# A two-layer mixer, dense and expert block on one core: stage orders, the last expert's down product and the place of the slot copy changed

**Profiler page.** The page is one execution under the profiler, slowest core; times in us unless marked ns, Lnnn a source line. Parts: engine busy times, 40 slices in busy tenths (PEclk is TensorE's granted clock), DMA queues, the critical chain, the costliest instruction groups (busy, mean ns, idle before and its releaser), DMA issues.

```text
span 1257.3 us, 17420 instructions
## 1 busy us (share of the span) xinstructions
PE 1225.8 (97%) x7081; PEld 1107.4 (88%) x7081; DVE 936.5 (74%) x678; ACT 788.3 (63%) x628; POOL 9.6 (1%) x14
## 2 busy tenths in 40 slices
PE   7999999999999999999999999999999999999996
PEld 7999999999999988888888888888888888888885
DVE  5555545445564668888888888888888888888885
ACT  5474544343557467767777777667677767676774
POOL 0000000000000000000000000000000000000000
PEclk9999999999999999999999999999999999999998
DMA  9554665553454549999999999999999999999992
GB/s 300 188 175 134 212 213 177 174 196 114 139 180 148 208 166 362 364 350 348 367 342 348 368 352 342 376 349 337 369 355 345 368 351 348 361 354 349 354 358 82
DMA packets 110303, 355.83 MB, mean 283 GB/s; under 512 B 6448, under 2 KB 66224, under 8 KB 102064
## 3 DMA queue, kind: packets, MB, share of 16 engines
q1 hardware_dynamic: 108832, 349.92, 77.5%
q0 software_dynamic: 1424, 5.24, 1.0%
HBM read 352.52 MB, written 2.62 MB: 282 GB/s over the span
## 4 chain that ended last, share of the span: by engine, by line
PE 91%; DVE 3%; ACT 3%; issue 3%; DMA 0%; DVEq 0%; SPq 0%; ACTq 0%
PE ps L1010 86%; PE ps L1318 2%; ACT whi L365 2%; PE ps L1096 1%; DVE wlo L626 1%; PE ps L1331 0%; DVE act_b L917 0%; DMA raw<-in_w_in_dram 0%; PE ps L1248 0%; PE ps L1125 0%; ACT pT L447 0%; PE ps L1157 0%; ACT z L428 0%; DVE xs L912 0%; DVE where L884 0%
## 5 line engine op out<-in xcount | busy, mean ns | idle before, releaser
L626 DVE TENSOR_TENSOR wlo<-raw,whi 128x2816 fp32r<-128x2816 f32 (+1 forms) x246 | 733.1, 2985 | 261.0 <-ACT whi L372 150.8
L365 ACT ACTIVATE whi<-raw 128x2816 fp32r<-128x2816 f32 x195 | 498.1, 2554 | 237.0 <-PE ps L1010 237.0
L1010 PE MATMUL ps<-whi,hThi 128*128 128x468 f32 (+2 forms) x1504 | 430.9, 342 | 4.5 <-ACT z L428 2.5
L1010 PE MATMUL ps<-wlo,hThi 128*128 128x468 f32 (+2 forms) x1504 | 423.8, 337 | 0.0
L1010 PE MATMUL ps<-whi,hTlo 128*128 128x468 f32 (+2 forms) x1504 | 423.7, 337 | 0.0
L1010 PEld LDWEIGHTS ps<-whi,hThi 128*128 128x128 f32 x1504 | 283.3, 191 | 24.4 <-issue 3.1
L1010 PEld LDWEIGHTS ps<-wlo,hThi 128*128 128x128 f32 x1504 | 285.6, 190 | 19.4
L1010 PEld LDWEIGHTS ps<-whi,hTlo 128*128 128x128 f32 x1504 | 285.5, 190 | 19.2
L372 ACT ACTIVATE whi<-raw 128x2048 fp32r<-128x2048 f32 (+1 forms) x51 | 111.1, 2179 | 149.8 <-PE ps L1010 141.3
L1010 PE MATMUL ps<-whi,aThi 128*128 128x512 f32 (+1 forms) x560 | 171.6, 352 | 1.5 <-DVE aTlo L787 1.5
L1010 PE MATMUL ps<-whi,aTlo 128*128 128x512 f32 (+1 forms) x560 | 168.3, 347 | 0.0
(11 more groups left out here) (168 smaller groups left out, 519.3 us busy)
## 6 DMA issues: line engine op xcount, KB each, us to landing
raw<-in_moe_w_gate_dram SPq DMA_DIRECT2D x64, 1408.0 KB, 8.2
raw<-in_moe_w_up_dram SPq DMA_DIRECT2D x64, 1408.0 KB, 8.5
raw<-in_moe_w_down_dram SPq DMA_DIRECT2D x64, 1408.0 KB, 8.3
raw<-in_w_in_dram SPq DMA_DIRECT2D x22, 1024.0 KB, 5.4
raw<-in_dense_w_gate_dram SPq DMA_DIRECT2D x8, 1408.0 KB, 6.1
raw<-in_dense_w_up_dram SPq DMA_DIRECT2D x8, 1408.0 KB, 6.1
raw<-in_dense_w_down_dram SPq DMA_DIRECT2D x8, 1408.0 KB, 6.4
raw<-in_w_out_dram SPq DMA_DIRECT2D x8, 1024.0 KB, 5.3
```

What stands on the lines that cost most here:

```text
L365: nc.scalar.activation(whi[:, s, first_part:], slot[:, first_part:], ACT.Copy).then_inc(hi_ready, 1)
L626: nc.vector.tensor_tensor(wlo[:, s, start:width], slot[:, start:width], whi[:, s, start:width].bitcast(f32), ALU.subtract).then_inc(lo_rea ...
L1010: return nc.tensor.matmul(out_ap, lhsT, rhs, start=start, stop=stop)
```

**Old kernel.**

| what | value |
|---|---|
| time of the profiled execution | 1259.11 us |
| span in the trace | 1257.3 us |
| TensorE busy | 1225.8 us (97%) |
| VectorE busy, ScalarE busy | 936.5 us (74%), 788.3 us (63%) |
| mean granted clock of TensorE | 0.994 |
| TensorE busy in 0 to 20 us, 20 to 40 us (clock) | 15.71, 17.54 us (1.00, 0.91) |
| in 60 to 130, 130 to 190 us | 67.19, 58.77 us |
| in 270 to 330, 380 to 430 us | 57.39, 48.86 us |
| in 430 to 480 us | 47.85 us |
| in 480 to 1240 us, the experts | 756.11 us |
| in 1240 us to the end | 6.37 us |

**Computes.**

```python
for l in range(DEPTH):                                   # 2 layers, 256 tokens of 1024
    h = rms_norm(x, g_mix[l])
    x = x + hybrid_mixer(h, w_in[l], ..., w_out[l])      # 2816 columns in, four mixers, 1024 out
    h = rms_norm(x, g_ffn[l])
    if l % 2 == 0:
        x = x + swiglu(h, dense_w_gate[0], dense_w_up[0], dense_w_down[0])        # 2816 wide
    else:
        x = x + moe_swiglu(h, router_w[0], moe_w_gate[0], moe_w_up[0], moe_w_down[0])  # 8 experts, top 2
return rms_norm(x, g_final)
```

**Change tried.** At the start the input x and the first gain are loaded by halves ahead of the first weight unit, which comes in halves too; filler products of a tile of ones run before and behind the first transposes. The first unit's result goes to two banks and is read before ScalarE splits unit 3. At the mixer's and the dense layer's last output unit, each of the two tiles of 128 tokens is added, scaled by the gain and transposed as soon as it is complete, and VectorE's splits stand behind these additions. The second half of the dense activations has buffers of its own. The router ranks the raw logits, with one subtraction and one comparison. In the expert loop VectorE's `slots_of` moves from behind the split of unit 9 to ahead of the split of unit 8; TensorE's part of it stays behind unit 6. The last two down units of the last expert run in column stages of 512, 256 and 256, with copies, combinations and squares by stage. The final norm follows directly where the count is at most 128, and the output leaves in four stores on two queues.

```diff
+STAGES = ((0, 512), (512, 256), (768, 256))
...
                     column_load(U_OUT[l] + i, w_out[l], KD, i * 256, 256)
             sp.dma_start(cst[:, 0:C_IOTA], consts[:, 0:C_IOTA]).then_inc(e_in, 16)
-            w_in_loads(0, 0, 1)
-            gain_load(g_mix[0], 0)
             for half in range(2):
                 cols = slice(half * D // 2, (half + 1) * D // 2)
+                sp.dma_start(gain[:, cols], g_mix[0, cols].partition_broadcast(P)).then_inc(g0_in if half == 0 else gain_in, 16)
                 sp.dma_start(xs[:, :, cols], x_t[:, :, cols]).then_inc(x_in[half], 16)
-            w_in_loads(0, 1, 2)
+            w0 = w_in[0].rearrange("(k p) n -> p k n", p=P)[:, :, 0:W]
+            for half, landed in enumerate((w0_in, raw_in[0])):
+                ks = slice(half * KD // 2, (half + 1) * KD // 2)
+                dst = raw[:, 0, 0:KD * W].rearrange("p (k n) -> p k n", k=KD)[:, ks, :]
+                sp.dma_start(dst, w0[:, ks, :]).then_inc(landed, 16)
+            w_in_loads(0, 1, 4)
             sp.dma_start(cst[:, C_IOTA:C_ALL], consts[:, C_IOTA:C_ALL]).then_inc(cst_in, 16)
-            w_in_loads(0, 2, 3)
             mixer_sgu(0)
+            w_in_loads(0, 4, 5)
             mixer_constants(0)
-            w_in_loads(0, 3, 11)
+            w_in_loads(0, 5, 11)
             gain_load(g_ffn[0], 1)
...
-                    if i < 13:
+                    if i < 13 and (l or i > 3):
                         split_w(U_IN[l] + i, KD * 256)
                     m = i - 3
                     act.wait_ge(unit_used, U_IN[l] + m + 1)
                     if m == 0:
                         act.wait_ge(rs_ready, 2 * l + 1)
                     for t in range(T):
-                        nc.scalar.activation(z[:, t, ORDER[m] * W:(ORDER[m] + 1) * W], ps[:, m % 2, t * W:(t + 1) * W],
+                        src = ps[:, 2 * t, 0:W] if l == 0 and m == 0 else ps[:, m % 2, t * W:(t + 1) * W]
+                        nc.scalar.activation(z[:, t, ORDER[m] * W:(ORDER[m] + 1) * W], src,
                                              ACT.Copy, scale=small[:, 6 + t:7 + t]).then_inc(z_ready, 1)
+                    if l == 0 and i == 3:
+                        split_w(U_IN[l] + i, KD * 256)
                     if i in (5, 7):
                         a = (i - 5) // 2
                         act.wait_ge(qk_filled, 2 * l + a + 1)
...
+            def tile_sum(sums, t, added):
+                xpart = xs[:, t, 768:1024]
+                nc.vector.tensor_tensor(xpart, sums, xpart, ALU.add).then_inc(added if t else tile_added, 1)
+            def tile_gained(q, xg, t):
+                nc.vector.tensor_tensor(xg[:, t, 768:1024], xs[:, t, 768:1024], gain[:, 768:1024],
+                                        ALU.mult).then_inc(xg_ready if t else xg_first, 1)
...
-                for j in range(4):
-                    if j < 3:
-                        split(U_OUT[l] + 3 + j, width=UE if j else KD * 256)
+                for j in range(3):
                     dve.wait_ge(unit_used, U_OUT[l] + j + 1)
                     sl = slice(j * 256, (j + 1) * 256)
                     nc.vector.tensor_tensor(xs[:, :, sl], ps[:, j, :].rearrange("p (t n) -> p t n", t=T), xs[:, :, sl],
                                             ALU.add).then_inc(x_ready, 1)
                     dve.wait_ge(x_ready, 4 * l + j + 1)
                     gained(2 * l + 1, xg, j)
+                    split(U_OUT[l] + 3 + j, width=UE if j else KD * 256)
+                for t in range(T):
+                    if t:
+                        dve.wait_ge(unit_used, U_OUT[l] + 4)
+                    else:
+                        dve.wait_ge(o3_filled, l + 1)
+                    tile_sum(ps[:, 3 - t, 0:256], t, x_ready)
+                    if t:
+                        dve.wait_ge(x_ready, 4 * l + 4)
+                    else:
+                        dve.wait_ge(tile_added, 2 * l + 1)
+                    tile_gained(2 * l + 1, xg, t)
             def dense():
                 for i in range(3, 27):
...
             logit, order, _, far, ex0, ex1, gate, slot, vmax, den = (rt[:, j, :, :] for j in range(10))
-            dve.wait_ge(rs_ready, 4)
+            above = yb[:, 0:T * NE * NE].rearrange("p (t e f) -> p t e f", t=T, e=NE)
+            raw_logit = ps[:, 0:T, 0:NE]
+            other = rt[:, 10, :, :].unsqueeze(2).to_broadcast([P, T, NE, NE])
+            own = rt[:, 10, :, :].unsqueeze(3).to_broadcast([P, T, NE, NE])
+            floor = cst[:, C_TIE:C_TIE + NE * NE].rearrange("p (e f) -> p e f", e=NE)
             dve.wait_ge(lg_filled, 1)
-            for t in range(T):
-                link(nc.vector.tensor_scalar(logit[:, t, :], ps[:, t, 0:NE], small[:, 6 + t:7 + t], None,
-                                             ALU.mult))
-            above = yb[:, 0:T * NE * NE].rearrange("p (t e f) -> p t e f", t=T, e=NE)
-            tied = yb[:, T * NE * NE:2 * T * NE * NE].rearrange("p (t e f) -> p t e f", t=T, e=NE)
-            other = logit.unsqueeze(2).to_broadcast([P, T, NE, NE])
-            own = logit.unsqueeze(3).to_broadcast([P, T, NE, NE])
-            lower = cst[:, C_TIE:C_TIE + NE * NE].rearrange("p (e f) -> p e f", e=NE)
-            link(nc.vector.tensor_tensor(above, other, own, ALU.is_gt))
-            link(nc.vector.tensor_tensor(tied, other, own, ALU.is_equal))
-            link(nc.vector.tensor_tensor(tied, tied, lower.unsqueeze(1).to_broadcast([P, T, NE, NE]), ALU.mult))
-            link(nc.vector.tensor_tensor(above, above, tied, ALU.add))
+            link(nc.vector.tensor_copy(rt[:, 10, :, :], raw_logit))
+            link(nc.vector.tensor_tensor(above, other, own, ALU.subtract))
+            link(nc.vector.tensor_tensor(above, above, floor.unsqueeze(1).to_broadcast([P, T, NE, NE]), ALU.is_gt))
             link(nc.vector.tensor_reduce(order, above, op=ALU.add, axis=AX.X))
             nc.vector.tensor_scalar(chosen[:], order, 1.5, None, ALU.is_lt).then_inc(msk_ready, 1)
+            dve.wait_ge(rs_ready, 4)
+            link(nc.vector.tensor_tensor(logit, rt[:, 10, :, :], small[:, 6:8].unsqueeze(2).to_broadcast([P, T, NE]), ALU.mult))
             link(nc.vector.tensor_reduce(vmax[:, :, 0], logit, op=ALU.max, axis=AX.X))
             nc.vector.tensor_tensor(ex0, logit, vmax[:, :, 0:1].to_broadcast([P, T, NE]), ALU.subtract).then_inc(ex_in, 1)
             dve.wait_ge(msk_ready, 1)
...
+                    if i == 8 and not last:
+                        slots_of(k, k0 + 2)
+                    if i == 28 and not last:
...
-                    if i == 9 and not last:
-                        slots_of(k, k0 + 2)
...
+            def y_lo_stage(stage, seen, count, done):
+                dve.wait_ge(seen, count)
+                c0, wd = STAGES[stage]
+                part = slice(c0 // P, (c0 + wd) // P)
+                nc.vector.tensor_tensor(y_lo[:, part, :],
+                                        ps[:, Y_BANK[stage], 0:wd].rearrange("p (k n) -> p k n", n=P),
+                                        y_hi[:, part, :].bitcast(f32), ALU.subtract).then_inc(done, 1)
+            def stage_add(stage, t, filled, count, added):
+                dve.wait_ge(filled, count)
+                c0, wd = STAGES[stage]
+                src = ps[:, STAGE_BANK[stage][t], 0:wd]
+                xpart = xs[:, t, c0:c0 + wd]
+                nc.vector.scalar_tensor_tensor(xpart, src, gate[:, t, NE - 1:NE], xpart,
+                                               ALU.mult, ALU.add).then_inc(added, 1)
+            def gained_low(t, added, count):
+                dve.wait_ge(added, count)
+                nc.vector.tensor_tensor(xg_ffn[:, t, 0:512], xs[:, t, 0:512], gain[:, 0:512], ALU.mult).then_inc(f_xg, 1)
+            def last_down(p):
+                c = 4 * NE * (p + 1)
+                y_lo_stage(0, m_yhi, 2 * NE * (p + 1) - 1, m_y)
+                y_lo_stage(1, sb_hi, p + 1, sb_lo)
+                stage_add(0, 0, c_filled, c - 3, c_added)
+                stage_add(0, 1, c_filled, c - 2, c_added)
+                dve.wait_ge(gainf_in, 16)
+                gained_low(0, c_added, c - 3)
+                stage_add(1, 0, sb_filled, 2 * p + 1, sb_added)
+                stage_add(1, 1, sb_filled, 2 * p + 2, sb_added)
+                y_lo_stage(2, m_yhi, 2 * NE * (p + 1), m_y)
+                stage_add(2, 0, c_filled, c - 1, c_added)
+                stage_add(2, 1, c_filled, c, c_added)
+                gained_low(1, c_added, c)
...
+            def final():
+                last_step = [0]
+                def flink(ins):
+                    last_step[0] += 1
+                    ins.then_inc(f_step, 1)
+                    dve.wait_ge(f_step, last_step[0])
+                dve.wait_ge(f_ss, 6)
+                sums = small[:, 36:42].rearrange("p (t j) -> p t j", t=T)
+                nc.vector.tensor_reduce(small[:, 42:44], sums, op=ALU.add, axis=AX.X).then_inc(f_v, 1)
+                dve.wait_ge(f_v, 1)
```

(181 more changed lines are left out.)

215 lines of the change are left out of this document (129 added, 86 removed).

**Outcome.** The edit saved 0.54% of the run time.

The changed kernel takes 1250.53 us (median of four runs, 1249.79 to 1252.99) against 1259.7 before; the ratio is 0.9946, 95% interval 0.9928 to 0.9964. The profiled execution took 1249.79 us, its span is 1248.0 us (before 1257.3). The kernels of the experiments ran later beside further runs of the kernel before, whose median was 1259.42 and 1257.59 us there; so their ratios are compared, not the medians.

What follows compares the result with a forecast made beforehand. The prediction took TensorE, busy for 97% of the span, to bound the kernel; its terms, -5 (start), -6 (stage borders with router), +4 (experts) and -2 (tail), sum to -9 us: 1251 us, range 1243.5 to 1256.5.

Steps and rivals of the forecast that it cites:

- Start: Kernel start: first unit some 2.5 us earlier, 2.5 us wait for ScalarE's read and some low clock gone; about 5 us won.
- Stage borders: Between stages ahead of the experts: about 5 of 10 us of TensorE's idle time won, 1 us more by router filler.
- Experts: Expert loop: the moved slot copy holds unit 8's split, products end 0.6 us later in each of seven experts; 4 us lost.
- Tail: Behind the last weight unit: half the combination moves under the product, additions shrink, last product about 1.4 us later; 2 us won.

**Why the total was right and its terms were not.**

The forecast was 1251 us in a range of 1243.5 to 1256.5, and faster; 1250.53 us were measured. The main cause is this: TensorE bounds the kernel, and the stages ahead of the experts became 12.70 us shorter. TensorE's idle time in them fell from 16.69 to 9.00 us, and its busy time, some of it at a lower clock, from 457.48 to 452.47 us. The loop over the experts took 3.06 us back and the end 0.34.

Of the 12.70 us, 5.24 are shown by undoing to come from the order of work on the engines. With TensorE's gating product put back behind its wait for the transposed probabilities, the two mixers' attention stages took 1.34 and 1.33 us longer. With the last output unit of each mixer undivided, VectorE's splits ahead of the sums made the two output stretches 1.18 and 1.39 us longer than splits behind them. With both outputs wholly as before, tiles undone too, the kernel took 1253.74 us (0.9969 of the kernel before, against 0.9946 for the changed one), and the two stretches grew by 1.46 and 1.84 us, as far as they had shrunk. A kernel with the gating product, the splits and the first read put back, but the last output unit still divided into tiles, took 1261.0 us, 1.0019 of the kernel before. It overstates what the orders are worth: the tiles then make a wait of their own in mid-unit (2.12 us), and the clock falls to 0.76. The gain of the start, the dense layer and the router, 6.73 us together, is read from the traces and was not undone by a run.

Four terms were off, by +2.36, -4.06, -0.94 and +2.34 us, and they cancelled to -0.30. So the total was hit in part by luck:

- **Start, put at -5 us, measured -2.64.** The step that failed is that the first unit would begin 2.5 us earlier, because x comes first. It began 0.94 us later (14.95 instead of 14.01 us). The first half of its weights, now behind x, landed at about 12.4 us, where the whole unit had landed at 6.6, and VectorE was held up to 11.04 us by the second half of x. The other half of the term held: TensorE's wait of 2.5 us for ScalarE's read of the first result went, and with it the stretch at low clock behind it (0.78 in 7.48 us). The read's new place ahead of the split of unit 3 is not what removed it, as with the read put back behind that split the start took only 0.36 us longer and the wait stayed away. By the traces it is the weights of unit 3, whose load the change issues ahead of the mixer's constants: ScalarE finds them there at 24.84 us, where before it waited 3.80 us for them, to 25.53. No run undid that alone.
- **Stage borders, put at -6 us with the router, measured -10.06.** That idle time of TensorE would shrink there is right; the term was too small. What the sum left out are the two mixers' attention stages: the gating product now fills the time in which TensorE waited for the transposed probabilities, 1.33 and 1.34 us. The outputs gave 3.30 us, of which 2.57 are the sums ahead of the splits and 0.73 the tiles. The dense layer gave 1.42 us. The rest, 2.67 us, lies in the router and the first expert's first units; there the ranking itself fell from 3.41 to 2.44 us. These last two were read from the traces and not undone.
- **Experts, put at +4 us, measured +3.06.** The step was that VectorE's slot copy (the next expert's slots, turned into row numbers), moved ahead of the split of unit 8, waits there for TensorE's slot product, and that two splits and the products come late by it. It holds: VectorE stands idle for 1.94 us. The size was 0.6 us an expert and is 0.44, of which 0.13 are the longer wait for the products and 0.21 a wait of unit 8's own products for their late split, which the sum did not have. With the copy back behind unit 9's split the kernel took 1248.29 us and the period of an expert was that of before, 99.13 us. With the copy between the two splits it took 1241.93 us, 98.30 us an expert, and no wait for the products was left. So what costs is the wait for a result that isn't there yet, not the copy's own 0.8 us.
- **Tail, put at -2 us, measured +0.34.** Two steps failed. The first is the delay of the last product of weights: 2.18 us instead of 1.4. The combines that moved forward take 1.41 us (0.93 and 0.48 between their rows), as forecast, but a stop for the last unit's split adds 0.20, and some 0.6 us are not taken apart. The second is what comes off behind that product: 1.84 us, where 2 us in all with a delay of 1.4 needed 3.4. Up to the final scaling 3.09 us did come off (7.68 us before, 4.59 after), mainly since the last additions take 0.88 us instead of 2.73. But from the scaling to the end of the span it takes 6.76 us instead of 5.51. About 1 us of that lies behind the last store, 1.9 us instead of 0.9. With the norm behind both branches again it is 0.8, but ScalarE then stops for 2.8 us at the branch ahead of the norm; that kernel's one time was 1251.42 us.

**What to carry to other kernels.**

Work that hangs on another engine's result belongs where that result is already there and where the queue has a gap of its own: the same 0.8 us of copy cost 0.44 us an expert in one place of VectorE's list and gave 0.83 back in the next. At a border between stages, let the engine that feeds the bounding one do the sum ahead of the preparation for later units: here that order brought 2.57 us, and dividing the sum into tiles 0.73. A forecast of many small terms can hit the total with each of them wrong, so compare the stages before a mechanism is believed.

**What the runs showed that was not expected.**

A skipped branch cost different amounts. Behind it ScalarE stood still for 0.20 us in the kernel before, and for 2.8 us in the changed kernel with the norm put back behind both branches. Why is not shown.

```profile
1245.42 1.28 ACT L599 ACT_TABLE_LOAD   x1 [0.20 <-issue]
```

At the start, loading x first brought its two halves in at about 7.6 and 10.95 us, where they had landed at about 9.9 and 11.4 before. The second half, issued at 2.65 us, gained half a microsecond, and the weights that moved behind x lost over 5 us. In the changed kernel 273 GB/s are moved on average up to 14.95 us, in the kernel before 300 GB/s up to 14.01 us.
